# Decay rows by transfers, two units by tile at two boundaries, and a layer on the raw stream

### What is the reference?

```python
def rmsnorm(x, w):
    xf = x.astype(jnp.float32)
    y = xf * lax.rsqrt(jnp.mean(xf * xf, axis=-1, keepdims=True) + RMS_EPS)
    return (y * w.astype(jnp.float32)).astype(x.dtype)
...
    # ssd_chunked: 16 heads of 64 channels in 2 groups
    seg = a_cs[..., :, None] - a_cs[..., None, :]
    decay = jnp.exp(jnp.where(causal, seg, -jnp.inf))
    cb = jnp.einsum("bclgn,bcsgn->bgcls", cc, bc)
    y_diag = jnp.einsum("bgcls,bgecls,bcsgep->bclgep", cb, decay, xdt)
...
    # second_block
        h = rmsnorm(x, mix_pre_norm[l])
        u = h @ w_in[l]
...
        x = x + rmsnorm(merged @ w_out[l], mix_post_norm[l])
        h = rmsnorm(x, ffn_pre_norm[l])
        up = causal_dwconv(h @ w_ffn_up[l], ffn_conv_w[l], ffn_conv_b[l])
...
        x = x + rmsnorm(f, ffn_post_norm[l])
...
    # third_block, layer 0; even_layer splits hn @ w_in into nine parts:
    #   aq, ak, av, a_down, a_gate for gated linear attention,
    #   bq, bk, bv, b_gate for sliding-window attention
        hn = rmsnorm_3(h, norm_gain[layer])
            h = h + even_layer(hn, w_in_even[i], ...)
```

### Which lines change?

The SSD's decay table is stored to DRAM and read back by eight transfers that repeat each head's row over 64 partitions, straight into tiles that the layer's later units fill; heads are treated in pairs. `dense_together` takes two units instead of three, and TensorE sums the squares of each tile in it, instead of GpSimd's chain of adds. The even layer of block 3 runs on raw x in all its units, so every result is multiplied by the reciprocal root when it leaves PSUM, on VectorE instead of a copy on ScalarE; the values, which have tokens on the partitions, take the root from a transposed copy. Normalised tiles are made no more.

```diff
-        SEG = [tiles(71, 3)[:, 0:3 * P], tiles(71, 3)[:, 3 * P:6 * P], tiles(61, 2)[:, 0:3 * P]]
-        LMASK = [tiles(74, 1), tiles(75, 1), tiles(12, 1)]
+        SEG = tiles(29, 24).rearrange("p (n h l) -> p n h l", h=2, l=3 * P)
+        FIRST_HEADS = 4
+        decay_rows = nc.dram_tensor("decay_rows", (P, SEQ), F32).ap()
...
-            def spread_decay(h):
-
-                pe.wait_ge(s.lmask_ready, h + 1)
-                if h >= 2:
-                    pe.wait_ge(s.seg_ready, h - 1)
-                bank, lm = B[4 + h % 2], LMASK[h % 3]
-                mm(bank[:, 0:SEQ], con("chunk_rows")[:, 0:P], lm)
-                mm(bank[:, SEQ:SSD_LEN], con("chunk_rows")[:, P:2 * P], lm[:, P:SEQ]).then_inc(s.bc_mm, 1)
-
             pe.wait_ge(s.xdt_ready, 4)
-            spread_decay(0), spread_decay(1)
-            in2(27)
-            for u in range(28, IN2):
+            for u in range(27, IN2):
...
                     continue
-                h = HEAD_AFTER[u]
-                if h + 2 < SSM_H:
-                    spread_decay(h + 2)
-                pe.wait_ge(s.m_ready, h + 1)
-                if h >= 4:
-                    pe.wait_ge(s.ya_pair, h // 2 - 1)
...
+                n = PAIR_AFTER[u]
+                pe.wait_ge(s.m_ready, n + 1)
+                if n >= 2:
+                    pe.wait_ge(s.ya_pair, n - 1)
+                outs = [B[6 + n % 2][64 * h:64 * h + 64, 0:SEQ] for h in range(2)]
+                parts = [slice((2 * n + h) * SSM_P, (2 * n + h + 1) * SSM_P) for h in range(2)]
+                for h in range(2):
+                    mm(outs[h], XDT[:, 0, parts[h]], SEG[:, n, h, 0:SEQ], True, False)
+                for h in range(2):
+                    last = mm(outs[h][:, P:SEQ], XDT[:, 1, parts[h]], SEG[:, n, h, SEQ:SSD_LEN], False, True)
+                last.then_inc(s.ssd_y, 1)
...
-            dense_together([(d2_block(u), u % UNITS, B[(PU2 + u) % 4], D1_UNITS + u + 1) for u in range(L_UP, L_UP + 3)],
-                           *normed, IN_AT["up"][0])
-            added_sums(7)
-            for u in range(3, 2 * FT):
+            dense_together([(d2_block(u), u % UNITS, B[(PU2 + u) % 4], D1_UNITS + u + 1) for u in range(L_UP, L_UP + 2)],
+                           *normed, IN_AT["up"][0], norm=7)
+            for u in range(2, 2 * FT):
                 unit2(L_UP + u, normed)
...
-            def mask_decay(h):
-
-                if h >= 3:
-                    act.wait_ge(s.bc_mm, h - 2)
-                fn(LMASK[h % 3], LCUM, ACT.Identity, scale=con("head_rows")[:, h:h + 1]).then_inc(s.lmask_ready, 1)
+            def spread_rows(first, end, arrived):
+
+                for t in range(TT):
+                    for c in range(2):
+                        src = bass.AP(decay_rows.tensor, decay_rows.offset + (32 * (2 * t + c) + first) * SEQ + P * t,
+                                      [[0, CHUNK], [SEQ, end - first], [1, SEQ - P * t]])
+                        dst = SEG.rearrange("p n h l -> p (n h) l")[CHUNK * c:CHUNK * (c + 1), first:end]
+                        act.dma_start(dst[:, :, SEQ * t:SEQ + P * t], src).then_inc(arrived, 16)
...
                 if k == 4:
+                    act.wait_ge(s.cs_ready, 1)
...
             in2(24)
 
+            act.wait_ge(s.rows_stored, 16)
+            spread_rows(0, FIRST_HEADS, s.first_rows)
+            spread_rows(FIRST_HEADS, SSM_H, s.other_rows)
             act.wait_ge(s.lam_ready, 1)
             act.wait_ge(s.ri_sig, KT)
-            act.wait_ge(s.cs_ready, 1)
-            mask_decay(0), mask_decay(1), mask_decay(2)
             in2(25)
...
             in2(27)
 
-            def decay(h):
-                act.wait_ge(s.seg_ready, h + 1)
-                fn(SEG[h % 3], SEG[h % 3], ACT.Exp).then_inc(s.seg_exp, 1)
+            def decay(n):
+                act.wait_ge(s.seg_ready, n + 1)
+                fn(SEG[:, n], SEG[:, n], ACT.Exp).then_inc(s.seg_exp, 1)
 
             decay(0), decay(1)
             for u in range(28, IN2):
+                if pair_of_room(u) in range(PAIRS):
+                    act.wait_ge(s.ssd_y, pair_of_room(u) + 1)
                 in2(u)
...
+                if u in PAIR_AFTER and PAIR_AFTER[u] + 2 < PAIRS:
+                    decay(PAIR_AFTER[u] + 2)
...
-            def segments(h):
-
-                dve.wait_ge(s.bc_mm, h + 1)
-                if h >= 3:
-                    dve.wait_ge(s.ssd_y, h - 2)
-                bank, seg = B[4 + h % 2], SEG[h % 3]
-                v.tensor_scalar(seg[:, 0:SEQ], bank[:, 0:SEQ], LSH[:, 0, h:h + 1], 0.0, ALU.subtract, ALU.min)
-                v.tensor_scalar(seg[:, SEQ:SSD_LEN], bank[:, SEQ:SSD_LEN], LSH[:, 1, h:h + 1], 0.0,
-                                ALU.subtract, ALU.min).then_inc(s.seg_ready, 1)
+            def segments(n):
+
+                for h in range(2):
+                    head, seg = 2 * n + h, SEG[:, n, h, :]
+                    if head == 0:
+                        dve.wait_ge(s.first_rows, 64)
+                    if head == FIRST_HEADS:
+                        dve.wait_ge(s.other_rows, 64)
+                    v.tensor_scalar(seg[:, 0:SEQ], seg[:, 0:SEQ], LSH[:, 0, head:head + 1], 0.0, ALU.subtract, ALU.min)
+                    last = v.tensor_scalar(seg[:, SEQ:SSD_LEN], seg[:, SEQ:SSD_LEN], LSH[:, 1, head:head + 1], 0.0,
+                                           ALU.subtract, ALU.min)
+                last.then_inc(s.seg_ready, 1)
...
-            def masked(h):
-
-                dve.wait_ge(s.seg_exp, h + 1)
-                v.tensor_tensor(SEG[h % 3], SEG[h % 3], CBM[:, h // 8, :], ALU.mult).then_inc(s.m_ready, 1)
+            def masked(n):
+
+                dve.wait_ge(s.seg_exp, n + 1)
+                v.tensor_tensor(SEG[:, n], SEG[:, n], spread(CBM[:, n // 4, :], 1, 2), ALU.mult).then_inc(s.m_ready, 1)
...
-                if u in HEAD_AFTER:
-                    h = HEAD_AFTER[u]
-                    if h + 1 < SSM_H:
-                        masked(h + 1)
-                    if h + 2 < SSM_H:
-                        segments(h + 2)
-                    if h % 2 and h >= 3:
-                        pair_out(h // 2 - 1)
+                if u in PAIR_AFTER:
+                    n = PAIR_AFTER[u]
+                    if n + 1 < PAIRS:
+                        masked(n + 1)
+                    if n + 2 < PAIRS:
+                        segments(n + 2)
+                    if n:
+                        pair_out(n - 1)
                 weight_low(u + AHEAD2)
...
-            add_normed(8, DO, after=lambda k: split_scaled_low(EVEN_LOW[:, k, :], X[:, k, :], EVEN_GAIN[:, k:k + 1], EVEN_HIGH[:, k, :]))
+            add_normed(8, DO, after=lambda k: split_scaled_low(H[:, k, :], X[:, k, :], EVEN_GAIN[:, k:k + 1], HH_plain[:, k, :]))
...
-            raw_even = by_tile(as_r(EVEN_HIGH)), by_tile(as_r(EVEN_LOW))
-            dense_together([(d2_block(u), u % UNITS, B[pu3(u) % 4], D1_UNITS + u + 1) for u in range(L_EVEN, L_EVEN + 3)],
-                           *raw_even, IN_AT["even_raw"][0])
-            added_sums(9)
+            dense_together([(d2_block(u), u % UNITS, B[pu3(u) % 4], D1_UNITS + u + 1) for u in range(L_EVEN, L_EVEN + 2)],
+                           *normed, IN_AT["even"][0], norm=9)
 
...
             def even(*units):
                 for n in units:
-                    unit3(L_EVEN + n, raw_even if n < RAW_EVEN else normed, "even" if n == RAW_EVEN else None)
-
-            even(3)
-
+                    unit3(L_EVEN + n, normed)
+
+            even(2, 3)
+
+            pe.wait_ge(s.norm_inverted, 10)
+            for t in range(TT):
+                last = nc.tensor.transpose(B[5][:, t * P:(t + 1) * P], RS[:, 1, t * P:(t + 1) * P], ident)
+            last.then_inc(s.gl_mm, 1)
             pe.wait_ge(s.dense_sb, pu3(L_EVEN) + 1)
...
+            def copy_values3(unit, units, dst, scale=None):
                 for t in range(TT):
                     unit_done(d2_block(unit), t == TT - 1)
-                    fn(dst[:, t, :], B[(pu3(unit) + t) % 4][:, 0:units * P], ACT.Copy).then_inc(s.dense_sb, 1)
+                    src = B[(pu3(unit) + t) % 4][:, 0:units * P]
+                    if scale is None:
+                        fn(dst[:, t, :], src, ACT.Copy).then_inc(s.dense_sb, 1)
+                    else:
+                        fn(dst[:, t, :], src, ACT.Copy, scale=scale[:, t:t + 1]).then_inc(s.dense_sb, 1)
                 for n in range(units):
...
             def even(*units):
+
                 for n in units:
-                    copy3(L_EVEN + n, tiles(n, 1))
+                    unit_done(d2_block(L_EVEN + n), block_ends(L_EVEN + n))
+                    weight_high(D1_UNITS + L_EVEN + n + AHEAD2)
...
+            even(0, 1, 2)
+            act.wait_ge(s.gl_mm, 1)
+            link(fn(TOKEN_RSTD, B[5][:, 0:SEQ].rearrange("p (t c) -> p t c", t=TT)[:, :, 0], ACT.Copy))
...
```

(111 more changed lines are left out.)

22 lines of the change are left out of this document (2 added, 20 removed).

### Where does the old version spend its time?

The page is one execution under the profiler, slowest core; times in us unless marked ns, Lnnn a source line. Parts: engine busy times, 40 slices in busy tenths (PEclk is TensorE's granted clock), DMA queues, the critical chain, the costliest instruction groups (busy, mean ns, idle before and its releaser), DMA issues.

```text
span 1901.4 us, 25204 instructions
## 1 busy us (share of the span) xinstructions
PE 1500.5 (79%) x10536; PEld 1026.7 (54%) x10536; DVE 738.9 (39%) x1158; ACT 604.6 (32%) x1022; POOL 93.2 (5%) x108
## 2 busy tenths in 40 slices
PE   6999996565665656665665668999998999998897
PEld 4887831111111111211111117999998999888897
DVE  4457600000000000000000006858687996578774
ACT  6444410000000000000000005685666765465554
POOL 0000200000000000000000000000002231120201
PEclk9999897888877788778788789999999999999999
DMA  9556699999999999999999995533454545443330
GB/s 399 215 227 260 266 397 429 430 428 427 430 428 428 429 428 429 427 430 428 427 430 428 428 428 230 203 109 139 174 213 159 183 178 182 173 171 126 134 125 23
DMA packets 48610, 570.28 MB, mean 300 GB/s; under 512 B 4624, under 2 KB 10896, under 8 KB 12048
## 3 DMA queue, kind: packets, MB, share of 16 engines
q1 hardware_dynamic: 43072, 559.96, 71.9%
q10 hardware_dynamic: 5456, 9.15, 1.4%
HBM read 564.89 MB, written 4.19 MB: 299 GB/s over the span
## 4 chain that ended last, share of the span: by engine, by line
PE 42%; DMA 40%; DVE 14%; ACT 3%; issue 1%; SPq 0%; ACTq 0%; POOL 0%; DVEq 0%; POOLq 0%
PE bank L1573 41%; DMA ring<-in_w_up 13%; DMA ring<-in_w_down 13%; DMA ring<-in_w_gate 12%; DVE ring_rounded L2314 4%; DVE work L916 2%; ACT work L1997 1%; DMA ring<-in_dense 1%; DVE work L906 1%; DVE rstd L2254 1%; ACT weights_high_rounded L1997 1%; DMA ring<-in_w_ada 1%; DVE x_resid L2296 0%; ACT L1997 0%; DVE ring_rounded L2325 0%
## 5 line engine op out<-in xcount | busy, mean ns | idle before, releaser
L1573 PE MATMUL bank<-ring,work 128*32 128x512 f32 x3008 | 481.6, 774 | 302.5 <-DMA ring<-in_w_up 125.4
L1573 PEld LDWEIGHTS bank<-ring,work 128*32 128x32 f32 x3008 | 94.0, 126 | 654.3 <-DMA ring<-in_w_up 207.4
L1997 ACT ACTIVATE work<-bank 128x256 f32<-128x256 f32 (+2 forms) x201 | 90.5, 464 | 1084.7 <-PE bank L1573 750.6
L2314 DVE TENSOR_TENSOR ring_rounded<-ring,weights_high_rounded 128x1024 fp32r<-128x1024 f32 x208 | 264.6, 1280 | 101.3 <-ACT weights_high_rounded L1997 101.3
L1997 ACT ACTIVATE weights_high_rounded<-ring 128x1024 fp32r<-128x1024 f32 x244 | 254.7, 1050 | 19.6 <-PE bank L1573 19.1
L2563 DVE TENSOR_TENSOR work<-work,bank 128x512 f32<-128x512 f32 x16 | 16.5, 1030 | 588.5 <-PE bank L1573 588.5
L1573 PE MATMUL bank<-h_high_rounded,weights_high_rounded 128*128 128x256 f32 x1200 | 182.1, 292 | 4.2 <-ACT h_high_rounded L1997 2.4
L1573 PE MATMUL bank<-work_rounded,weights_high_rounded 128*128 128x256 f32 x1280 | 173.9, 287 | 9.3 <-ACT work_rounded L1997 9.3
L1573 PE MATMUL bank<-h_high_rounded,ring_rounded 128*128 128x256 f32 x1200 | 165.3, 278 | 6.3 <-DVE ring_rounded L2314 3.9
L1573 PEld LDWEIGHTS bank<-work_rounded,weights_high_rounded 128*128 128x128 f32 x1280 | 162.1, 193 | 14.0 <-ACT work_rounded L1997 8.8
L1573 PEld LDWEIGHTS bank<-h_high_rounded,weights_high_rounded 128*128 128x128 f32 x1200 | 158.2, 192 | 13.9 <-issue 10.6
(11 more groups left out here) (256 smaller groups left out, 1302.5 us busy)
## 6 DMA issues: line engine op xcount, KB each, us to landing
ring<-in_w_down SPq DMA_DIRECT2D x64, 2048.0 KB, 16.1
ring<-in_w_gate SPq DMA_DIRECT2D x63, 2048.0 KB, 16.3
ring<-in_w_up SPq DMA_DIRECT2D x61, 2048.0 KB, 16.4
ring<-in_dense SPq DMA_DIRECT2D x60, 2048.0 KB, 8.2
ring<-in_w_ada SPq DMA_DIRECT2D x12, 2048.0 KB, 13.7
work<-in_w_up SPq DMA_DIRECT2D x3, 1024.0 KB, 14.6
bias_diagonals<-work SPq DMA_DIRECT2D x2, 1536.0 KB, 9.6
ring<-in_dense SPq DMA_DIRECT2D x2, 1024.0 KB, 18.6
```

What stands on the lines that cost most here:

```text
L1573: return nc.tensor.matmul(o, lhsT, rhs, start=start, stop=stop)
L1997: return nc.scalar.activation(o, i, f, **kw)
L2314: v.tensor_tensor(as_r(w), w, w_high[:, buffer, :], ALU.subtract).then_inc(s.w_low, 1)
```

### How fast was the old version?

| what | value |
|---|---|
| median of 3 runs | 1907.3 us (1898.62 to 1908.11) |
| profiled execution, its own time | 1903.25 us |
| its span in the trace | 1901.4 us |
| busy in the span: TensorE, VectorE, ScalarE, GpSimd | 79%, 39%, 32%, 5% |
| chain that ended last: TensorE, DMA, VectorE | 42%, 40%, 14% |
| two transfers of 1024 KB each on ScalarE's queue (the attention bias), median from issue to landing | 13.1 us |
| TensorE's waits in 1640 to 1902 us: for ScalarE's rounded tiles, for VectorE's weight parts | 6.5 us in 6, 6.1 us in 3 |

### What happened to the run time?

Change in run time: -0.88%.

The changed kernel takes 1885.7 us (median of 7 runs, 1884.93 to 1890.86); the kernel before took 1907.3 us beside it (1898.62 to 1908.14, 7 runs). The ratio is 0.9912, 95% interval 0.9897 to 0.9928: 0.9% faster, some 17 us. (The two medians lie 21.6 us apart, the means of the seven runs 17.5 us; this document goes by the ratio.) The profiled execution has a span of 1888.4 us against 1901.4 us.

The account below looks back on a forecast made before the run. The prediction took TensorE to set the pace behind the experts' transfers, summed 8 - 2 - 1 - 1 = 4 us or so of gain and, with the median before near the top of its runs, forecast 1902 us, between 1891 and 1911.

Parts of the forecast that it names:

- TensorE sets the pace there: Behind the experts' transfers, 1300 to 1325 us: TensorE busy for all 25.00 us, VectorE 20.81, so less TensorE work shortens the run.
- The size of the spreading: In the SSD: sixteen pairs of spreading matmuls go, 4.8 + 3.1 = 7.9 us busy, counted as 8 us on the path.
- The wait: In the SSD: the decay rows must be there at unit 28, so some 2 us may be waited for.
- The boundaries: At the two raw boundaries: VectorE sets the pace, at least 0.72 + 0.55 us per tile; 1 us lost at each.
- The even layer: VectorE's balance nothing, 4.8 against 4.6 us; evictions behind the softmax may make TensorE wait 1 or 2 us more.

### Why was the prediction wrong?

The forecast was 1902 us, in a range from 1891 to 1911, for 8 us gained in the SSD, 2 lost to a wait, 1 lost at each raw boundary and 1 or 2 in the even layer. These terms give 2 to 3 us; its own sum took off 1 us twice and not three times, and came to 4. It was right that TensorE sets the pace there and that work taken from it shortens the run; the gain measured is 17 us by the ratio (0.9912, interval 0.9897 to 0.9928), four times that sum.

The main cause is the SSD on TensorE: the spreading was worth more than was counted, and the products of two heads, now side by side, overlap. The part of the input layer that holds the SSD went from 125.18 to 113.46 us. By the starts of TensorE's instructions, the 64 records of spreading in the trace took 12.82 us and are gone; the 64 records of the heads' products went from 12.71 to 6.41 us; the dense matmuls between them, with the waits ahead of them, went from 90.3 to 97.7 us. That is 12.82 + 6.30 - 7.4 = 11.7 us. With this part of the change alone on the kernel before, the time was 0.9946 of it (0.9925 to 0.9967).

The steps that failed, one by one:

- **The size of the spreading.** The prediction took 16 of 26 records, by their busy time, for sixteen heads: 7.9 us. But one f32 matmul stands as two records here, so sixteen heads have 32 records of each of the two shapes, and the 26 were those that fell into the window. The whole is 15.8 us by busy time and 12.8 us by starts. With the spreading matmuls put back into the changed kernel, their results unused, their records took 11.25 us, and the time rose from 0.9912 to 0.9976 of the kernel before.
- **The products of a pair.** The prediction gave nothing for them, since their number does not change. But the two heads of a pair write partitions 0 to 63 and 64 to 127, their weights take 64 columns of the array each, and the change puts them side by side. Such neighbours overlap: one pair holds TensorE for 0.80 us, one head alone for 0.79. In one pair the records of the two heads start 0.007 us apart, two records of the same head 0.27 us. With the second head moved behind the next unit, and nothing else changed, the records took 12.70 us again and the stage 8.15 us more. The Trainium skill has this in "TensorE: Matmul & The Clock Gate", Part 3 (packing small matmuls by row and column tiling): matmuls whose outputs start at different partition strips, 32 wide in its measured cases, run at the same time in one array. The trace agrees, here with strips of 64 partitions and 6.3 us saved in 32 matmuls.
- **The wait.** The 2 us were put down to rows that land late. (The forecast took 13.1 us as the landing of 1.5 MB; in the trace that figure belongs to transfers of 1024 KB each.) They land in time: the last transfer lands at 1272.3 us, 12.7 us after its issue, and VectorE turns to the twelve later heads, to which it belongs, at 1277.7 without idling. What costs is the issue. Eight transfers hold ScalarE's queue from 1253.98 to 1262.80 us, so that it rounds the next weights late and VectorE behind it makes the products' inputs late; TensorE then idles for 4.7 us, its granted clock falls to 0.54 in the 5 us behind, and a unit at that clock takes some 2.5 us longer: 7 us instead of 2. With the transfers issued by the idle GpSimd, the wait of 4.7 us went and the stage gained 2.75 us; 3.2 us of waiting for the first pair's mask took its place. Whether the whole run gains by that, the times do not show (0.9899 of the kernel before, interval 0.9874 to 0.9924, against 0.9912).
- **The boundaries.** Each was forecast 1 us slower, on the ground that VectorE sets the pace there with 0.72 and 0.55 us for a split and an add. Those were means over two kinds: in the trace of before the same split takes 0.48 us, or 0.96 to 1.00 when it starts while GpSimd adds squares, and the add 0.42 or 0.95. The change takes GpSimd's adds away, and VectorE passes the eight tiles in 8.22 us instead of 11.01. With the adds put back and unused it took 10.98 us again (one execution), and the stage around norm 9 lost 1.8 of the 2.2 us that it had gained. Around norm 7 the changed kernel gained only 0.8 us. With the same instructions TensorE ended its last sum of squares there 12.1 us after the first residual add, against 10.6 at norm 9, for its granted clock fell to 0.78 and 0.66 over 6 us; it stayed at 1.00 at norm 9, and at both in the kernel before (12.9 us). Why it fell at one of them alone is open: in the 3 us ahead TensorE was busy for 1.54 us both times. Three variants of the changed kernel show the same, 11.9 to 12.1 us at norm 7 with a lower clock and 10.6 at norm 9 without.
- **The even layer.** The forecast let eight splits go and eleven evictions come to VectorE, 4.8 against 4.6 us, and feared a wait of 1 or 2 us for the evictions. The balance was right: nineteen evictions at 0.42 us stand where eight stood, and the eight splits are gone. No wait for them came: in the changed kernel TensorE waits for none of these evictions, and the layer behind norm 9 took 1.3 us less. That gain is not resolved: the kernel with the SSD's part alone, whose even layer is that of before, took 1.0 us less in the same stretch.

The doubling at the boundary, in the trace of the kernel before: VectorE's timeline at norm 9 (start, length, both in us), then GpSimd's:

```profile
1657.15 0.42 DVE L2296 TENSOR_TENSOR x_resid<-x_resid,work 128x256 f32<-128x256 f32 x1
1657.48 0.99 DVE L2248 SCALAR_TENSOR_TENSOR work_rounded<-x_resid,params,work_rounded 128x256 fp32r<-128x256 f32 x1
1658.40 0.41 DVE L2287 TENSOR_TENSOR work<-work,rstd 128x256 f32<-128x256 f32 x1
1658.74 0.95 DVE L2296 TENSOR_TENSOR x_resid<-x_resid,work 128x256 f32<-128x256 f32 x1
1659.61 0.47 DVE L2248 SCALAR_TENSOR_TENSOR work_rounded<-x_resid,params,work_rounded 128x256 fp32r<-128x256 f32 x1
...
1657.46 0.73 POOL L1539 TENSOR_TENSOR squares<-squares 128x256 f32<-128x256 f32 x1 [13.52 <-ACT squares L1997]
1658.50 0.91 POOL L1539 TENSOR_TENSOR squares<-squares 128x256 f32<-128x256 f32 x1 [0.30 <-ACT squares L1997]
```

The split that starts at 1657.48, just behind GpSimd's add at 1657.46, takes 0.99 us; the one at 1659.61, with GpSimd idle, takes 0.47. The product at 1658.40 starts ahead of GpSimd's add at 1658.50, keeps its 0.41 us, and it is the add that takes 0.91 instead of 0.73. The Trainium skill says so in "SBUF — State Buffer", "SBUF: two separate sides": VectorE and GpSimd share a pair of ports that whoever starts first holds for a whole instruction, also against a VectorE instruction with two inputs in SBUF. The trace agrees, with 0.95 against 0.42 us for the residual add.

### What carries over to other kernels?

Before pricing what a change removes, compare the count of records with the number of instructions that the program issues: here one f32 matmul is two records, and the spreading was priced at 7.9 us where its records were busy for 15.8. Where a group's mean lies between two lengths, look at the single instructions and at what ran beside the long ones. When work goes to a transfer, price its issue on the engine that issues it as well as its landing: here eight issues held ScalarE's queue for 8.8 us, and the rows had landed before VectorE turned to them.

### What was not expected of the hardware?

- Two heads' f32 products with 64 output partitions each, next to each other in TensorE's order, took 0.80 us of it, one head's alone 0.79 us.
- Eight transfers that repeat rows over 64 partitions took ScalarE 0.64 to 1.3 us each to issue, the last one 3.16 us; on GpSimd's queue the same eight took 0.6 to 0.8 us each.
- 4.7 us of idle TensorE were followed by 5 us at a granted clock of 0.54, and the unit of 24 matmuls behind the wait took 5.3 us instead of some 2.8.
- With the same instructions and the same 1.54 us of work in the 3 us ahead, TensorE's granted clock fell to 0.78 and then 0.66 at norm 7 and stayed at 1.00 at norm 9.
- A 128x256 residual add on VectorE took 0.95 us instead of 0.42 when it started while GpSimd added squares.
